# Gate of the recurrent branch projected as three packed tiles of 128 channels

### What does this kernel compute?

```python
M_HEADS = 4; M_DH = 96; M_W = M_HEADS * M_DH        # 384 channels of the recurrent branch
proj = h @ w_in
(mu, mv, mi, mf, mz, aq, ak, av, az, sq, sk, sv, sz) = jnp.split(proj, OFFSETS, axis=-1)
# mlstm_branch: chunked recurrence h over 4 heads of 96, then
h = h * lax.rsqrt(jnp.mean(h * h, axis=-1, keepdims=True) + EPS)
h = h.reshape(B, S, M_W) * hn_g
y_m = (h + skip * cu) * jax.nn.silu(mz)             # mz: the gate, 384 channels
y_a = swa_branch(aq, ak, av, a_sinks) * jax.nn.silu(az)      # az: 384 channels
y_s = stickbreak_branch(sq, sk, sv) * jax.nn.silu(sz)        # sz: 256 channels
y = jnp.concatenate([y_m, y_a, y_s], axis=-1) @ w_out
```

### What was edited?

The gate of the recurrent branch is projected in three tiles of 128 channels: tile h has the 96 channels of head h and 32 channels of the fourth head. Ring tile T_MZ + 3 stays in the numbering but carries nothing (T_SKIP). Fill products go from 144 to 128, seven per step instead of eight. The first load of the output gate's rows moves ahead of the third tile. The fourth head is combined in three pieces of 32 rows.

```diff
--- before.py
+++ after.py
@@ -158,7 +158,6 @@
         sz = part(3072, (2, S))
         gated_raw = part(0, (5, S))
         gated_parts = [place("gated_high", [P, 5, S], A_BIG + 4 * 9216, F32R), place("gated_low", [P, 5, S], A_BIG, F32R)]
-        mz = part(5120, (M_H, S), M_D)
         mz_packed = part(5120, (3, S))
         mz_high = [place("mz_high0", [P, S], A_BIG + 4 * 13312, F32R)[:, :], place("mz_high1", [P, S], 4 * 5120, F32R)[:, :],
                    place("mz_high2", [P, S], A_BIG + 4 * 8192, F32R)[:, :]]
@@ -403,7 +402,8 @@
         tiles = []
         T_IN = len(tiles)
         T_MU, T_MZ, T_AZ, T_SZ, T_AQ, T_AK, T_SK, T_SQ = (T_IN + n for n in (0, 4, 8, 11, 13, 16, 17, 19))
-        tiles += [1] * 13 + [2] * 3 + [1] * 5
+        T_SKIP = T_MZ + 3
+        tiles += [1] * 4 + [2] * 3 + [0] + [1] * 5 + [2] * 3 + [1] * 5
         T_YM = len(tiles)
         tiles += [2] * 4
         T_OUT = len(tiles)
@@ -727,21 +727,25 @@
             n = [m for m, (i_, j_, count) in enumerate(DOWN_PIECES) if i_ == i and j_ <= j < j_ + count][0]
             return a_raw[:, n % 2, j - DOWN_PIECES[n][1], :]
 
-        FILLS = 2 * (M_H + 3 + 2)
+        FILLS = 2 * (3 + 3 + 2)
+
+        def fill_tile(c_):
+
+            return T_MZ + c_ + (c_ >= 3)
 
         def filling(f):
 
             c_, half = f // 2, slice(512 * (f % 2), 512 * (f % 2) + 512)
             o = 7 if 4 <= f < 12 else 7 - f % 2
-            if c_ < M_H:
-                return M_D, o, mz[:, c_, half]
-            if c_ < M_H + 3:
-                return P, o, az[:, c_ - M_H, half]
-            return P, o, sz[:, c_ - M_H - 3, half]
+            if c_ < 3:
+                return P, o, mz_packed[:, c_, half]
+            if c_ < 6:
+                return P, o, az[:, c_ - 3, half]
+            return P, o, sz[:, c_ - 6, half]
 
         def FILLED(t):
 
-            return 32 + 8 * (t + 1)
+            return 32 + 7 * (t + 1)
 
         def mkt(t):
 
@@ -823,10 +827,10 @@
             load(qk[:, 1], m_wk[0].rearrange("h d e -> d h e"), s.qk_in)
             for h in range(2, M_H):
                 joined(T_MU + h, win_v, ((C_MU + M_D * h, M_D),))
-            for h in range(M_H):
-                if h == 3:
+            for h in range(3):
+                if h == 2:
                     load_gate(0)
-                joined(T_MZ + h, win_v, ((C_MZ + M_D * h, M_D),))
+                joined(T_MZ + h, win_v, ((C_MZ + M_D * h, M_D), (C_MZ + 3 * M_D + 32 * h, 32)))
             for i in range(3):
                 load_gate(2 * i + 1)
                 load_gate(2 * i + 2)
@@ -1153,7 +1157,7 @@
 
                 f, k = n // 8, n % 8
                 m, o, _ = filling(f)
-                t = T_MZ + f // 2
+                t = fill_tile(f // 2)
                 if k == 0:
                     if f % 2 == 0:
                         pe.wait_ge(s.w_split, splits(t))
@@ -1272,7 +1276,7 @@
                 last.then_inc(s.mo_done, 1)
             fill(4)
             gate_sums()
-            fill(24)
+            fill(20)
             pe.wait_ge(s.ht_ready, 1)
             for n in range(2 * M_H):
                 h, half = n // 2, n % 2
@@ -1891,8 +1895,13 @@
                     f(z, bank(o)[0:m, :], ACT.Copy).then_inc(s.fill_free, 1)
                     copied[0] += 1
                     if n % 2:
-                        t = T_MZ + n // 2 + 2
-                        high(t, KC * (M_D if t < T_AZ else P))
+                        t = fill_tile(n // 2)
+                        if t + 2 == T_SKIP:
+                            a.nop().then_inc(s.w_hi, 1)
+                        else:
+                            high(t + 2)
+                        if t + 1 == T_SKIP:
+                            high(t + 3)
 
             hr = lambda i: gate_rows[i]
             a.wait_ge(s.mvg_in, 32)
@@ -1910,10 +1919,10 @@
             f(hr(2), hr(2), ACT.Ln, bias=1.0).then_inc(s.rows_acted, 1)
             a.wait_ge(s.conv_done, 1)
             copy_out(J_IN + 6, [cp(mu[:, 0, 3:S + 3], m=M_D)])
-            high(T_MZ, KC * M_D)
+            high(T_MZ)
             a.wait_ge(s.conv_done, 2)
             copy_out(J_IN + 7, [cp(mu[:, 1, 3:S + 3], m=M_D)])
-            high(T_MZ + 1, KC * M_D)
+            high(T_MZ + 1)
             a.wait_ge(s.rows_made, 2)
             f(sc[32:36, 0, :], sc[32:36, 0, :], ACT.Exp)
             f(sc[64:68, 0, :], hr(6), ACT.Exp, scale=-1.0)
@@ -1951,9 +1960,9 @@
                 if t >= 1:
                     a.wait_ge(s.mstate, t)
                 f(intra, ps[:, 2560:2560 + 388], ACT.Copy).then_inc(s.mintra, 1)
-            a.wait_ge(s.fill_free, 2 * M_H)
-            for h in range(M_H):
-                ins = f(mz[:, h, :], mz[:, h, :], ACT.Silu)
+            a.wait_ge(s.fill_free, 6)
+            for k in range(3):
+                ins = f(mz_packed[:, k, :], mz_packed[:, k, :], ACT.Silu)
             ins.then_inc(s.mz_ok, 1)
             for h in range(M_H):
                 f(cu[:, h, :], cu[:, h, :], ACT.Copy, scale=cols[0:M_D, V_SKIP + h:V_SKIP + h + 1])
@@ -2514,8 +2523,15 @@
 
             def fill_lows(upto):
 
-                while 16 * (lowered[0] - 1) <= upto and lowered[0] < FILLS // 2 + 2:
-                    low(T_MZ + lowered[0], KC * (M_D if lowered[0] < M_H else P))
+                while lowered[0] < FILLS // 2 + 3:
+                    t = T_MZ + lowered[0]
+                    if 16 * (lowered[0] - 1 - (t > T_SKIP + 2)) > upto:
+                        return
+                    if t == T_SKIP:
+                        v.wait_ge(s.w_hi, splits(t))
+                        v.nop().then_inc(s.w_split, 1)
+                    else:
+                        low(t)
                     lowered[0] += 1
 
 
@@ -2551,14 +2567,14 @@
             chain(v.tensor_tensor_scan(hr(6), hr(3), hr(0), 0.0, add, mx))
             chain(tt(sc[0:4, 0, :], hr(0), hr(5), sub))
             tt(sc[0:4, 1, :], hr(5), hr(6), sub)
-            low(T_MZ, KC * M_D)
+            low(T_MZ)
             v.tensor_copy(mrow[:, 0, 1:TB], hr(6)[:, P - 1:S - P:P])
             chain(tt(mrow[:, 1, :], hr(5)[:, P - 1:S:P], hr(6)[:, P - 1:S:P], sub))
             chain(tt(mrow[:, 2, :], mrow[:, 1, :], mrow[:, 0, :], add))
             tt(chunked(sc[32:36, 0, :]), chunked(sc[0:4, 1, :]), per(mrow[:, 0, :]), add)
             tt(chunked(sc[96:100, 0, :]), chunked(sc[0:4, 0, :]), per(mrow[:, 1, :]), add).then_inc(s.rows_made, 1)
             convolved(2)
-            low(T_MZ + 1, KC * M_D)
+            low(T_MZ + 1)
             v.wait_ge(s.rows_up, 2)
             v.tensor_copy(sc[:, 2, :], bank(4, 2))
             v.tensor_copy(car.rearrange("p h t -> p (h t)"), ps[:, 0:M_H * TB]).then_inc(s.rc_ok, 1)
@@ -2616,7 +2632,7 @@
             chain(tt(hn[:, :, 0:M_D], hn[:, :, 0:M_D], over(f1), mul))
             chain(tt(sqs, hn[:, :, 0:M_D], hn[:, :, 0:M_D], mul))
             v.tensor_reduce(f2, sqs, AX.X, add).then_inc(s.ms_sum, 1)
-            fill_lows(FILLED(TB - 1) + 28)
+            fill_lows(FILLED(TB - 1) + 24)
             v.wait_ge(s.ms_root, 1)
             chain(v.reciprocal(f1, f3))
             tt(hn[:, :, 0:M_D], hn[:, :, 0:M_D], over(f1), mul).then_inc(s.ht_ready, 1)
@@ -2625,16 +2641,21 @@
                 h, half = n // 2, n % 2
                 c_ = slice(512 * half, 512 * half + 512)
                 v.wait_ge(s.ht_done, n + 1)
-                tmp = sc[0:M_D, 3, c_]
-                stt(tmp, ps[0:M_D, 2048 + 512 * (n % 2):2560 + 512 * (n % 2)], cols[0:M_D, V_NG + h:V_NG + h + 1],
-                    cu[:, h, c_], mul, add).then_inc(s.ht_copied, 1)
-                v.wait_ge(s.ht_copied, n + 1)
+                src = ps[:, 2048 + 512 * (n % 2):2560 + 512 * (n % 2)]
                 if h < 3:
-                    tt(mz[:, h, c_], tmp, mz[:, h, c_], mul)
+                    tmp = sc[0:M_D, 3, c_]
+                    stt(tmp, src[0:M_D], cols[0:M_D, V_NG + h:V_NG + h + 1], cu[:, h, c_], mul, add).then_inc(s.ht_copied, 1)
+                    v.wait_ge(s.ht_copied, n + 1)
+                    tt(mz_packed[0:M_D, h, c_], tmp, mz_packed[0:M_D, h, c_], mul)
                 else:
-                    for k in range(3):
+                    tmps = [sc[M_D:P, r_, c_] for r_ in (3, 0, 1)]
+                    for k, tmp in enumerate(tmps):
                         rows = slice(32 * k, 32 * k + 32)
-                        tt(mz_packed[M_D:P, k, c_], tmp[rows], mz[rows, 3, c_], mul)
+                        ins = stt(tmp, src[rows], cols[rows, V_NG + h:V_NG + h + 1], cu[rows, h, c_], mul, add)
+                    ins.then_inc(s.ht_copied, 1)
+                    v.wait_ge(s.ht_copied, n + 1)
+                    for k, tmp in enumerate(tmps):
+                        tt(mz_packed[M_D:P, k, c_], tmp, mz_packed[M_D:P, k, c_], mul)
             fill_lows(8 * FILLS)
             v.wait_ge(s.big_hi, 2)
             tt(av_part[1], av_raw, av_part[0].bitcast(F32), sub).then_inc(s.big_split, 1)
```

### What did one profiled run look like?

One profiled execution on the slowest core, in us unless ns is written; L12 is line 12 of the kernel. 1 busy time (PEld: TensorE's weight loads), 2 busy tenths in 40 slices (PEclk: granted clock), 3 DMA queues, 4 the chain that ended last, 5 costly groups with the idle time before them and its releaser, 6 DMA issues.

```text
span 2915.0 us, 39666 instructions
## 1 busy us (share of the span) xinstructions
PE 2773.0 (95%) x15525; PEld 2259.5 (78%) x15525; DVE 1986.0 (68%) x3255; ACT 1175.1 (40%) x2081; POOL 120.4 (4%) x167
## 2 busy tenths in 40 slices
PE   6999999798999998999999999899979999999999
PEld 4878875477888776878888888778668788888887
DVE  6435226876446665587777687689975877777885
ACT  4333236733237775343333344411153433333443
POOL 1030000410310000000000000000000000000000
PEclk9999999998999999999999999899989999999999
DMA  7020210034100002232332563211003322325632
GB/s 283 17 85 22 65 34 6 10 105 119 46 8 1 2 2 94 101 104 100 109 115 97 210 221 98 65 51 44 17 29 102 107 99 106 116 100 208 224 95 101
DMA packets 186851, 256.27 MB, mean 88 GB/s; under 512 B 29703, under 2 KB 138667, under 8 KB 182187
## 3 DMA queue, kind: packets, MB, share of 16 engines
q1 hardware_dynamic: 182672, 232.45, 24.5%
q10 hardware_dynamic: 3995, 21.30, 1.8%
HBM read 186.62 MB, written 67.11 MB: 87 GB/s over the span
## 4 chain that ended last, share of the span: by engine, by line
PE 68%; DVE 7%; ACT 2%; issue 1%; DMA 0%; DVEq 0%; ACTq 0%
PE ps L1645 28%; PE ps L1653 14%; PE ps L1600 11%; PE ps L1429 4%; PE ps L1483 2%; PE ps L1532 2%; PE ps L1501 2%; PE ps L1709 2%; PE ps L1148 1%; PE ps L1760 1%; PE ps L1027 1%; PE ps L1746 0%; PE ps L1407 0%; PE ps L1542 0%; PE ps L1477 0%
## 5 line engine op out<-in xcount | busy, mean ns | idle before, releaser
L1645 PE MATMUL ps<-x_ops,w_ring 128*128 128x512 f32 x3696 | 840.3, 389 | 6.5 <-ACT even_rows L2271 3.4
L1645 PEld LDWEIGHTS ps<-x_ops,w_ring 128*128 128x128 f32 x3696 | 693.1, 188 | 151.8 <-issue 8.0
L1653 PE MATMUL ps<-a_ring,w_ring 128*128 128x512 f32 x1848 | 419.5, 389 | 0.0
L1653 PEld LDWEIGHTS ps<-a_ring,w_ring 128*128 128x128 f32 x1848 | 346.8, 188 | 72.4 <-DVE w_ring L3026 0.5
L1600 PE MATMUL ps<-h_high,ring_parts 128*128 128x512 f32 x1024 | 320.3, 394 | 17.4 <-DVE h_low L2493 9.0
L2213 ACT ACTIVATE w_ring<-ring 128x512 fp32r<-128x512 f32 x230 | 144.1, 628 | 300.8 <-PE ps L1645 284.8
L1600 PEld LDWEIGHTS ps<-h_high,ring_parts 128*128 128x128 f32 x1024 | 193.8, 190 | 62.7 <-issue 12.8
L2456 DVE TENSOR_TENSOR ring_parts<-ring,ring_parts 128x1024 fp32r<-128x1024 f32 (+2 forms) x77 | 91.6, 1192 | 210.1 <-ACT ring_parts L1845 209.6
L1600 PE MATMUL ps<-h_low,ring_parts 128*128 128x512 f32 x512 | 201.2, 393 | 0.0
L3026 DVE TENSOR_TENSOR w_ring<-ring,w_ring 128x512 fp32r<-128x512 f32 x230 | 158.2, 688 | 38.7 <-ACT w_ring L2213 38.7
L1845 ACT ACTIVATE ring_parts<-ring 128x1024 fp32r<-128x1024 f32 (+2 forms) x77 | 75.9, 990 | 254.8 <-PE ps L1600 177.1
(11 more groups left out here) (490 smaller groups left out, 4612.9 us busy)
## 6 DMA issues: line engine op xcount, KB each, us to landing
a_raw<-act_kept SPq DMA_DIRECT2D x70, 512.0 KB, 3.8
act_kept<-even_rows SPq DMA_DIRECT2D x12, 1536.0 KB, 5.1
act_kept<-odd_rows SPq DMA_DIRECT2D x10, 1536.0 KB, 5.1
ring<-in_ffn_w_gate_dram SPq DMA_DIRECT2D x12, 1024.0 KB, 5.8
ring<-in_ffn_w_up_dram SPq DMA_DIRECT2D x12, 1024.0 KB, 6.0
ring<-in_conv_w_pw_dram SPq DMA_DIRECT2D x24, 512.0 KB, 3.9
late<-in_ffn_w_gate_dram SPq DMA_DIRECT2D x10, 1024.0 KB, 5.7
late<-in_ffn_w_up_dram SPq DMA_DIRECT2D x10, 1024.0 KB, 6.0
```

Of the source, the lines that this page charges most:

```text
L1645: last = mm(o, w_ring[:, i % 4, wp_, P * k:P * k + P], x_ops[:, X_OP[p], rp_, k, :], start=p in "176" and k == 0 and p_ == 0, stop=k == 3 ...
L1653: last = mm(bank(OUT_BANK[DOWN_GROUP[p] + c_]), w_ring[:, (A_UNITS + b) % 4, wp_, P * c_:P * c_ + P], a_ring[:, b % 4, rp_, :], start=p in ...
```

### How fast was the old version?

| | |
|---|---|
| median of three runs | 2922.03 us |
| profiled execution, its own time | 2916.77 us |
| its span | 2915.0 us |
| TensorE matmul busy | 2773.0 us (95%) |
| VectorE busy | 1986.0 us (68%) |
| ScalarE busy | 1175.1 us (40%) |
| mean granted TensorE clock | 0.98 |

### What was predicted before the run?

The prediction took TensorE to bound the stretch from 130 to 330 us. Its four terms, net of removed products, summed as 7.3 + 1.0 + 6.6 + 1.3 = +16 us, giving 2938 us, range 2928 to 2946.

### Did it help?

The kernel now needs 0.86% more time.

| | before | changed |
|---|---|---|
| median | 2921.36 us | 2949.44 us |
| range | 2914.99 to 2923.93 us | 2942.82 to 2950.12 us |
| ratio | 1 | 1.0086, 95% interval 1.0067 to 1.0104 |
| profiled execution, its own time | 2916.77 us | 2950.12 us |
| its span | 2915.0 us | 2948.4 us |

The kernel is slower by about 28 us, 0.86%. There are 48 matmuls less (15477 instead of 15525), and TensorE is busy for 12 us more: the matmuls that are left ran longer, which points to the clock (a mean of 0.97 against 0.98).

The account below looks back on a forecast made before the run.

Parts of the forecast that it names:

- A late third tile: Gate projection: third tile's load waits for the fourth convolution, delaying ScalarE's SiLUs; queries and keys start at about 171, +7.3 us.
- Waits inside the recurrence: Recurrence: products 40, 48, 56, 72 and 80 wait, 6.5 us, against 5.5 us of products removed: +1.0 us.
- its own five terms: Recurrence: about 0.85 us each at products 40, 56, 72 and 80, and 3.0 us at product 48.
- Normalising behind the query tile's subtraction: Before the transposes: VectorE subtracts the query tile first; recurrence end to transposes takes 27.4 us instead of 20.8, +6.6.
- The last head's combine in pieces: After the transposes: three multiply-adds instead of one delay value weights and next query tile, taking back four removed products: +1.3 us.
- The rival that the waits would be absorbed: Whole stretch: other engines absorb the waits, 11.0 us come off in full, 2911 us; faster by over 0.2% given 0.07.

Follow-up runs that it names:

- the variant in which the waits of the recurrence were gone: Changed kernel with gate rows loaded after the third tile, normalising first, second query tile loaded before value weights, and eight products per step: 2919.56 us, ratio 0.9986.

### Why was the prediction wrong?

The prediction had the direction and the places right, slower by waits in four places, but gave +16 us (2938, at most 2946) where +28 was measured (2949.44 against 2921.36). The main cause of the measured outcome: the change puts waits made by program order on TensorE's path, the longer ones (2.2 to 6.6 us) are each followed by matmuls at half the clock, and together they outweigh the 11 us of removed products. The packing is not what makes the kernel slower: with three waits taken away (gate rows loaded after the third tile, rows normalised ahead of the query tile's subtraction, second query tile loaded ahead of the value weights) the packed kernel was level with the kernel before, 1.0005 (0.9993 to 1.0017), and with eight products per step as well 0.9986 (0.9967 to 1.0004). Nor did it show a gain clear of noise, so most of the 11 us did not come off even there. The third of these edits was not tried on the kernel before.

The kernel before has two traces. In one the clock held until the queries and keys (0.83 from 160 to 170 us), in the other it fell at 150 us. The changed kernel's trace has that fall, so it is read beside the second one. Times are starts, in us:

| | before, clock up | before, clock fell | changed | last two, step by step |
|---|---|---|---|---|
| queries and keys | 163.85 | 170.87 | 173.81 | +2.9 |
| copy that ends the recurrence | 258.09 | 267.64 | 274.37 | +3.8 |
| transposes | 279.84 | 289.40 | 304.12 | +8.0 |
| value weights | 331.3 | 340.8 | 362.4 | +6.9 |
| span | 2915.0 | 2927.4 | 2948.4 | -0.6 |

- **A late third tile (its load queued behind the gate rows), +7.3 us: mechanism right, size wrong.** The tile's load was issued at 161.9 us instead of the forecast 158.4, ScalarE rounded it at 167.1, and queries and keys followed its four SiLUs, as was said. But the prediction measured from a trace in which the clock was up. Where it falls anyway, the decay matmuls ahead of the queries and keys last nearly as long as ScalarE's wait, and the load order adds only 2.9. With the load order alone undone the changed kernel kept its time (2947.46 against 2949.44). In the kernel before, this one line cost 10.6 us by medians. Both fit two delays that lie side by side, of which the longer one counts.
- **Waits inside the recurrence, +1.0 net: undersized.** All five waits sit where they were put: products 40, 56, 72 and 80 with 0.69 to 0.78 us of idle time and product 48 with 2.89, 5.7 us in all where 6.5 was forecast (its own five terms add up to 6.4) and 5.5 us of products were removed. Yet the step took 3.8. Most of the rest is behind the wait of 2.89: from one step's queries and keys to the next it took 15.6 us there (205.01 to 220.63) against 10.8 in the step without a wait (232.39 to 243.23), with the clock at 0.83. The steps with the short waits took 11.8. Eight products per step gave back 5.3 us.
- **Normalising behind the query tile's subtraction, +6.6: right, and again short.** Measured +8.0, with the wait of 6.55 us for VectorE in the trace. Product 96 did wait for ScalarE (2.18 us), and the clock fell behind that too, 0.83 from 280 to 290 us. Turning the order of normalising and subtraction round was worth 9.4 to 11.4 us, since the slow matmuls of the transposes at 304 to 310 us (0.66) went with it.
- **The last head's combine in pieces, +1.3: this step failed by the most.** Measured +6.9. The prediction took the stall for the second query tile as nearly paid for by the four removed products. But the last head's multiply-adds ended 20.7 us after the transposes started (324.83 - 304.12; 15.2 in the kernel before, 295.08 - 279.84), which released the value weights' load. Of these 5.5 us the first transposes at half clock made 2.6, and three multiply-adds in place of one 2.9: with the normalising put first, and so the transposes at full clock, the end came 18.1 us after their start. The query tile behind the value weights was rounded 10.5 us after that (9.7 in the kernel before), TensorE waited 5.3 us and came back at a clock of 0.81 to 0.85. Loading the tile first made this stretch 7.7 us shorter, more than the wait of 5.4 us that it removed.

The step that failed is the one that the sum left out: a wait was priced by its length alone, and the longer waits on TensorE cost their length and the slow matmuls behind them. The four places measured 2.9, 3.8, 8.0 and 6.9 us, 21.6 in all against the forecast 16, on a kernel of the same clock; that the first term was 4.4 too high hid a part of what the others lacked. The rest of the way to 28 is the kernel before's own variation: the execution that the changed kernel is read beside took 2929.47 us, 8 more than the median of 2921.36. Its two spans differ by 12.4 us, and 9.5 of these are there by the start of the value weights. Whether the change makes the fall at 150 us more frequent, and so owns these 7 us too, is open. The rival that the waits would be absorbed (2911 us) fell, and so did the one tried in the experiments, that the packing itself costs the time.

The Trainium skill, page "TensorE: Matmul & The Clock Gate", section "What's actually happening", calls the throttled state the default and activity what releases it, with two levels, and says that the point at which the clock rises varies between runs of one kernel. This case's traces agree on the two levels, 0.50 and 1.00. Here it is the fall that came in one execution and not in another: the same instructions of the kernel before ran at 1.00 in one and 0.66 in the other (150 to 160 us).

### What carries over to other kernels?

Work that fills another chain's latency is worth only what the chain leaves over: after 48 matmuls were removed, TensorE stood for 7.16 us before the transposes in the variant in which the waits of the recurrence were gone. When a change alters the number of pieces of such filler, go through every place where the old count lined up with something (a copy, a ring slot, a bound such as `+ 24` that now takes in one tile more), since each engine works in program order. Price each new wait of some microseconds on TensorE by its length and the slow matmuls behind it, and take two traces of the kernel before where its clock dips anywhere.

### What did the hardware show?

Executions of the same program on one chip differ by up to 16 us of 2920 (2915.28 to 2931.22), and in the two traces the largest difference lies in the stretch of eight pairs of decay matmuls of 4 rows, with fill products between them: 1.12 us per pair in one and 18.2 us for the stretch, 2.07 for two of the eight in the other and 23.4 us.

VectorE's subtraction of a 128x1024 weight tile takes 1.23 us, but took 3.13 in the packed kernel with the gate rows loaded after the third tile and the rows normalised first, while GpSimd summed the gate rows (GpSimd from 208.62 to 210.96, VectorE from 208.92). In the changed kernel the same subtraction started at 211.71, after GpSimd was done, and took 1.23. TensorE's wait for it grew from 2.89 to 4.79. The timelines of DVE and of POOL:

```profile
208.92 3.13 DVE L2464 TENSOR_TENSOR ring_parts<-ring,ring_parts 128x1024 fp32r<-128x1024 f32 x1 [2.27 <-ACT ring_parts L1848]
```

```profile
208.62 2.34 POOL L3549 TENSOR_TENSOR gate_sum<-gate_sum,gate_raw 128x1024 f32<-128x1024 f32 x1
```

The Trainium skill, page "GPSIMD Engine Reference", section "Specifications", says that GpSimd's interfaces to SBUF are shared with VectorE and that instructions with two inputs from there contend; these rows agree, 3.13 against 1.23 us.
